# Low-half subtractions of a layer's projections moved from VectorE to GpSimd, with a new ScalarE order

**Profile.** One profiled execution on the slowest core, in us unless ns is written; L12 is line 12 of the kernel. 1 busy time (PEld: TensorE's weight loads), 2 busy tenths in 40 slices (PEclk: granted clock), 3 DMA queues, 4 the chain that ended last, 5 costly groups with the idle time before them and its releaser, 6 DMA issues.

```text
span 1099.3 us, 13888 instructions
## 1 busy us (share of the span) xinstructions
PE 1038.0 (94%) x4890; PEld 836.8 (76%) x4890; DVE 894.7 (81%) x903; ACT 640.1 (58%) x582; POOL 184.5 (17%) x186
## 2 busy tenths in 40 slices
PE   4898998999998999889999999999999999999966
PEld 2676676688886888878888888888888888888842
DVE  2767689986887446769999999999999999999937
ACT  5758788811113111436767677777777776767714
POOL 0110010000000000022632323231313132322300
PEclk9999999999999999989999999999999999999988
DMA  9820202324736332579999999999999999999449
GB/s 327 287 63 1 77 1 77 115 77 158 247 134 254 125 118 110 207 282 421 424 387 385 385 372 385 375 384 383 378 387 376 386 376 384 384 391 384 178 170 394
DMA packets 73869, 295.38 MB, mean 269 GB/s; under 512 B 12679, under 2 KB 47591, under 8 KB 61544
## 3 DMA queue, kind: packets, MB, share of 16 engines
q1 hardware_dynamic: 64024, 277.54, 66.8%
q0 software_dynamic: 9504, 16.80, 4.0%
q10 hardware_dynamic: 304, 0.57, 0.1%
HBM read 283.33 MB, written 29.36 MB: 284 GB/s over the span
## 4 chain that ended last, share of the span: by engine, by line
PE 62%; DVE 5%; DMA 5%; issue 1%; ACT 1%; SPq 0%; POOLq 0%; DVEq 0%; ACTq 0%
PE lat L741 11%; PE lat L743 11%; PE lat L742 11%; PE main L741 8%; PE main L742 8%; PE main L743 8%; PE main L1030 3%; PE b L1060 1%; DMA fin_y<-y_d 1%; DVE rows L1716 1%; DMA piece<-in_w_in 1%; PE b L913 1%; DMA m_d<-m_row 1%; DVE odd_sum L1716 1%; PE lat L906 1%
## 5 line engine op out<-in xcount | busy, mean ns | idle before, releaser
L1782 DVE TENSOR_TENSOR w_lo<-raw,w_hi 128x2048 fp32r<-128x2048 f32 x192 | 428.7, 2286 | 19.4 <-ACT w_hi L1328 19.4
L1328 ACT ACTIVATE w_hi<-raw 128x2048 fp32r<-128x2048 f32 x192 | 353.5, 1910 | 4.7 <-PE lat L743 4.5
L741 PE MATMUL lat<-w_hi,xT_hi 128*128 128x512 f32 x512 | 206.0, 402 | 2.6 <-DVE xT_lo L2019 2.6
L743 PE MATMUL lat<-w_hi,xT_lo 128*128 128x512 f32 x512 | 200.2, 391 | 0.0
L742 PE MATMUL lat<-w_lo,xT_hi 128*128 128x512 f32 x512 | 199.6, 390 | 0.0
L741 PE MATMUL main<-h_hi,ws_hi 128*128 128x512 f32 x320 | 128.9, 403 | 4.6 <-DVE ws_lo L1732 3.9
L674 POOL DMA_INDIRECT y_d<-y_e,id_now x32 | 67.6, 2112 | 349.4 <-DVE y_e L2034 347.3
L743 PE MATMUL main<-h_hi,ws_lo 128*128 128x512 f32 x320 | 125.2, 391 | 0.0
L742 PE MATMUL main<-h_lo,ws_hi 128*128 128x512 f32 x320 | 125.1, 391 | 0.0
L741 PEld LDWEIGHTS lat<-w_hi,xT_hi 128*128 128x128 f32 x512 | 96.5, 189 | 29.2 <-DVE w_lo L1782 7.7
L743 PEld LDWEIGHTS lat<-w_hi,xT_lo 128*128 128x128 f32 x512 | 96.1, 188 | 21.0
(11 more groups left out here) (310 smaller groups left out, 1545.8 us busy)
## 6 DMA issues: line engine op xcount, KB each, us to landing
raw<-in_exp_w_gate SPq DMA_DIRECT2D x32, 2048.0 KB, 13.0
raw<-in_exp_w_up SPq DMA_DIRECT2D x32, 2048.0 KB, 15.0
raw<-in_exp_w_down SPq DMA_DIRECT2D x32, 2048.0 KB, 14.5
piece<-in_ada_w SPq DMA_DIRECT2D x16, 1024.0 KB, 5.3
piece<-in_w_in SPq DMA_DIRECT2D x10, 1024.0 KB, 6.3
ada_buf<-in_ada_w SPq DMA_DIRECT2D x8, 1024.0 KB, 13.0
fin_y<-y_d SPq DMA_DIRECT2D x8, 1024.0 KB, 12.0
x_all<-in_x SPq DMA_DIRECT2D x2, 2048.0 KB, 11.3
```

Of the source, the lines that this page charges most:

```text
L741: pe.matmul(out_ap, a[0], b[0], start=first, stop=False)
L743: return pe.matmul(out_ap, a[1], b[0], start=False, stop=last)
L1328: act.activation(w_hi[k][:], raw[c.slot][:, UNIT * hf:UNIT * hf + UNIT], ACT.Copy).then_inc(S["hi_done"], 1)
L1782: dve.tensor_tensor(w_lo[k][:], raw[c.slot][:, UNIT * hf:UNIT * hf + UNIT], w_hi[k][:], ALU.subtract)\
```

**Old kernel.**

- measured, median of 3 runs: 1099.05 us (1098.83 to 1101.17)
- the profiled execution's own time: 1101.17 us
- its span in the profile: 1099.3 us
- TensorE matmul busy: 1038.0 us, 94%
- VectorE busy: 894.7 us, 81%
- ScalarE busy: 640.1 us, 58%
- GpSimd busy: 184.5 us, 17%
- mean granted TensorE clock: 0.982

**Computes.**

```python
xr_l, gr_l, v_l, bgt_l, cgt_l = jnp.split(h_lat @ w_in, splits, axis=-1)
...
a_l, b_l = rglru_coeffs(xc_l, rg_wa[di], rg_ba[di], rg_wx[di], rg_bx[di], rg_lambda[di])
hsum_l = hsum_l + linear_scan(a_l, b_l, h0, reverse)
...
y_rnn_l = jax.nn.gelu(gr_l, approximate=True) * hsum_l.astype(x.dtype)
y_conv_l = bgt_l * grid_short_conv(cgt_l * v_l, sc_conv_w, rows)
x = x + g1 * (jnp.concatenate([y_rnn_l, y_conv_l], axis=-1) @ w_out)
...
x = x + g2 * hier_moe(m_l, *moe_args).reshape(x.shape)
```

**Modification.** The 18 subtractions `lo2` to `lo19` and the eight `yl0` to `yl7` (the low halves of y, for the output projection) leave VectorE's program and go to GpSimd, which runs them in the order in which ScalarE makes the high halves. GpSimd's zeroing of `rows` keeps its wait for six finished tiles and now stands behind `lo6`. In ScalarE's order `post1 split3` (the evacuation of tile 1 from PSUM and the high half of tile 3's weights) move ahead of `si0 sr0 te0` (the first gates' sigmoids and coefficients), and `post9` moves ahead of `split11`. The order of what stays on VectorE is unchanged.

```diff
--- before.py
+++ after.py
@@ -80,18 +80,17 @@
 
 
 ACT_ORDER = order("""
-    post0 split2 si0 sr0 te0 post1 split3 si1 root0 sr1 te1 post2 split4 root1 sr2 te2 si2 post3 split5 root2 yhi0 si3
+    post0 split2 post1 split3 si0 sr0 te0 si1 root0 sr1 te1 post2 split4 root1 sr2 te2 si2 post3 split5 root2 yhi0 si3
     sr3 te3 post4 split6 root3 sr4 te4 si4 post5 split7 root4 yhi1 si5 sr5 te5 post6 split8 root5 sr6 te6 si6 post7 split9
-    root6 yhi2 si7 sr7 te7 post8 split10 root7 split11 post9 yhi3 split12 split13 yhi4 split14 yhi5 split15 post14
+    root6 yhi2 si7 sr7 te7 post8 split10 root7 post9 split11 yhi3 split12 split13 yhi4 split14 yhi5 split15 post14
     split16 post15 split17 split18 split19 yhi6 wo0 wo1 wo2 yhi7 wo3""")
 
 
 DVE_ORDER = order("""
-    cva0 cvb0 lo2 ix0 sq0 ix1 sc0 lo3 cva1 sq1 cvb1 lo4 sc1 yrnn0 sq2 ix2 lo5 sc2 yl0 ix3 cva2 sq3 cvb2 lo6 sc3 yrnn1 sq4
-    ix4 lo7 ada0 sc4 yl1 ix5 cva3 sq5 cvb3 lo8 sc5 yrnn2 sq6 ix6 lo9 ada1 sc6 yl2 ix7 ada2 sq7 lo10 sc7 lo11 yrnn3 v10
-    lo12 ada3 yl3 v11 lo13 ada4 ada5 b12 lo14 row0 row1 yl4 ada6 b13 lo15 row2 row3 yl5 ada7 ada8 lo16 row4 row5 ada9
-    lo17 ada10 row6 row7 ada11 v16 lo18 row8 row9 ada12 v17 lo19 row10 row11 ada13 ada14 b18 yl6 row12 row13 ada15 wo0
-    wo1 b19 yl7 row14 row15 wo2 wo3""")
+    cva0 cvb0 ix0 sq0 ix1 sc0 cva1 sq1 cvb1 sc1 yrnn0 sq2 ix2 sc2 ix3 cva2 sq3 cvb2 sc3 yrnn1 sq4 ix4 ada0 sc4 ix5 cva3
+    sq5 cvb3 sc5 yrnn2 sq6 ix6 ada1 sc6 ix7 ada2 sq7 sc7 yrnn3 v10 ada3 v11 ada4 ada5 b12 row0 row1 ada6 b13 row2 row3
+    ada7 ada8 row4 row5 ada9 ada10 row6 row7 ada11 v16 row8 row9 ada12 v17 row10 row11 ada13 ada14 b18
+    row12 row13 ada15 wo0 wo1 b19 row14 row15 wo2 wo3""")
 
 
 class Own:
@@ -627,9 +626,19 @@
                               allow_small_or_imprecise_dtypes=True))
             own.wait()
             pool.memset(ones_e[:], 1.0).then_inc(S["consts_set"], 1)
-            pool.wait_ge(S["m_hi"], 2)
-            pool.wait_ge(S["m_lo"], 1)
-            pool.tensor_tensor(ws_lo[1][:], tile_weights(1), ws_hi[1][:], ALU.subtract).then_inc(S["m_lo"], 1)
+            def low(n):
+
+                pool.wait_ge(S["m_hi"], n + 1)
+                if n == 1:
+                    pool.wait_ge(S["m_lo"], 1)
+                pool.tensor_tensor(ws_lo[n % 2][:], tile_weights(n), ws_hi[n % 2][:], ALU.subtract).then_inc(S["m_lo"], 1)
+
+            def y_low(tile):
+                pool.wait_ge(S["yhi_set"], tile + 1)
+                src = gelu_g[tile % 2] if tile < CT else conv_y[tile % 2]
+                pool.tensor_tensor(y_lo[tile][:], src[:], y_hi[tile][:], ALU.subtract).then_inc(S["ylo_set"], 1)
+
+            low(1)
             own.did(pool.memset(w_route[:], 0.0))
 
             pool.wait_ge(S["c_set"], 1)
@@ -640,8 +649,16 @@
                 pool.memset(t[:, CTX:LAT], 0.0).then_inc(S["pads_set"], 1)
             own.wait()
             pool.memset(gate_w[:], 0.0).then_inc(S["gatew_zero"], 1)
-            pool.wait_ge(S["main_done"], 6)
-            pool.memset(rows[:], 0.0).then_inc(S["rows_zero"], 1)
+            for name, n in ACT_ORDER:
+                if name == "split":
+                    low(n)
+                    if n == 6:
+
+                        pool.wait_ge(S["main_done"], 6)
+                        pool.memset(rows[:], 0.0).then_inc(S["rows_zero"], 1)
+                elif name == "yhi":
+                    y_low(n)
+
 
             def gather(b, first):
                 if not first:
@@ -1725,17 +1742,6 @@
                 w, at = divmod(a * PIECE, D)
                 dve.tensor_copy(rows[:, w, at:at + PIECE], (b7, b6)[a % 2][:, 0:PIECE]).then_inc(S["row_set"], 1)
 
-            def low(n):
-
-                dve.wait_ge(S["m_hi"], n + 1)
-                dve.wait_ge(S["m_lo"], n)
-                dve.tensor_tensor(ws_lo[n % 2][:], tile_weights(n), ws_hi[n % 2][:], ALU.subtract).then_inc(S["m_lo"], 1)
-
-            def y_low(tile):
-                dve.wait_ge(S["yhi_set"], tile + 1)
-                src = gelu_g[tile % 2] if tile < CT else conv_y[tile % 2]
-                dve.tensor_tensor(y_lo[tile][:], src[:], y_hi[tile][:], ALU.subtract).then_inc(S["ylo_set"], 1)
-
             def out_low(i):
                 dve.wait_ge(S["wo_hi_s"], i + 1)
                 dve.tensor_tensor(wo_lo[:, 2 * i:2 * i + 2, :].rearrange("p j n -> p (j n)"),
@@ -1743,7 +1749,7 @@
                                   wo_hi[:, 2 * i:2 * i + 2, :].rearrange("p j n -> p (j n)"), ALU.subtract).then_inc(S["wo_lo_s"], 1)
 
             run = {"wo": out_low, "cva": conv_first, "cvb": conv_second, "sq": one_less, "ix": i_times_x, "sc": scan, "yrnn": y_rnn, "v": conv_v, "b": conv_b,
-                   "ada": ada2, "row": row_out, "lo": low, "yl": y_low}
+                   "ada": ada2, "row": row_out}
             for name, *at in DVE_ORDER:
                 run[name](*at)
```

**After the run.** The kernel now needs 0.77% more time.

The changed kernel takes 1110.96 us (median of 8 runs, 1107.47 to 1113.87), beside 1100.5 us for the kernel before in the same comparison. The ratio is 1.0077, with a 95% interval of 1.0056 to 1.0096, so it is slower, by about 8.5 us. The profiled execution of the changed kernel has a span of 1106.8 us, 7.5 us more than before.

A forecast was written before the change was run, and what follows sets the result against it. TensorE was taken to bound the stretch: -4.9 - 3.9 - 1.6 - 1.0 + 2.4 + 1.5 = -7.5 us, one taken back for waits that only move, so -6.5 us: 1092.5 us, between 1088.0 and 1099.0 us.

The forecast's parts named there:

- what the move costs VectorE: Gated projection tiles to output projection: work leaving VectorE counts only where TensorE waited; GpSimd's subtraction takes 2.39 instead of 1.20 us.
- the last modulation piece: At the output projection: VectorE arrives about 3 us earlier; its release starts the load for the third wo piece.
- The rival: VectorE and GpSimd hinder each other in SBUF: 26 pairs, 31 us added, about a quarter passed on, 1107 us; slower 0.12.
- The 3.0 us wait at tile 3: Projection tiles: the larger part of TensorE's 3.9 us of ws_lo waits, all counted as won back.
- its clock dip: After the 3 us ws_lo wait: granted clock 0.92 over 20 us, 1.6 us counted as won back.
- the 0.9 us wait for another ws_lo: Projection tiles: the smaller part of TensorE's 3.9 us of ws_lo waits, all counted as won back.
- The evacuation and split ahead of the first gates: First gates, ScalarE's order: TensorE lacks a gate result for 2.44 us, plus perhaps 1.5 us of lowered clock.
- the 4.9 us at wo_lo: Output projection: TensorE's wait for wo_lo, the whole 4.9 us expected back.
- The clock dip behind it: After the wo_lo wait at the output projection: lowered clock, an estimated 1 us counted as won back.

**Why the prediction was wrong.**

The forecast was 1092.5 us; the kernel took 1110.96 us. The main cause is that GpSimd's subtractions hold up VectorE. With GpSimd's subtractions replaced by writes of about the same length that read nothing, and nothing else altered, the changed kernel went from 1.0077 to 0.9922 of the time before, 0.0155 or some 17 us; with ScalarE's old order the same edit was worth 0.0126, some 14 us (1103.78 to 1089.69 us). GpSimd's busy time (249 to 251 us) and the instructions of VectorE were the same in each pair. The zeros that the writes leave do not speed TensorE up: from 240 to 260 us, with no wait, it makes 90 matmuls at the full clock in the kernel before and in the one with memsets and the old order. ScalarE's new order comes second: on top of the move it costs 0.0069 (1.0077 against 1.0008 with the old order put back).

**The step that failed: what the move costs VectorE.** The prediction said that what leaves VectorE counts only where TensorE waited for it, and its sum has no term for VectorE being held by GpSimd. It priced the subtraction on GpSimd, 2.39 us, as late arrival only. In the trace 24 of the 26 moved subtractions catch a VectorE instruction that starts while they run, and that one does not end until GpSimd's has: 2.62 us instead of 0.48, 3.57 instead of 1.50, a scan 2.72 instead of 0.69. This adds 50.3 us to VectorE, 2.1 us for each caught, against the 31.7 us taken off. VectorE's busy time rose from 894.7 to 913.3 us. It was to arrive at the last modulation piece about 3 us earlier and arrived some 6 us later (its last one-input product there starts at 337.24 us, 331.08 us before).

The Trainium skill has this rule, in "SBUF — State Buffer", section "Who interferes with whom": a VectorE instruction with two inputs in SBUF contends with a GpSimd instruction that reads SBUF, not with one that only writes, and the shared ports are an exclusive lock. By that rule nearly all of this VectorE program was exposed. The trace agrees: the two-input instructions were held by the subtractions, and stayed at 0.48 us through memsets. The same section has VectorE's two-port modes, which a single-input tensor_scalar can enter, contend with GpSimd too; the 128x1024 tensor_scalar took 2.83 us instead of 0.75 us where it met a subtraction at 251 us, and 1.42 us where it met a memset at 227 us in the kernel with memsets and the old order.

**The rival was named, and its time was near by luck.** The prediction's own way to a slower kernel was this one, at 1107 us, with a chance of 0.12: each of 26 pairs holds VectorE for GpSimd's 2.39 us in place of its own 1.2 us, 31 us more VectorE time in all, and a quarter of that is passed on, 8 us. The measured net is 18.6 us (50.3 added, 31.7 taken off), and the kernel is 8.5 us slower, nearly half of it: too much time for VectorE and too small a share cancelled. It also took VectorE to be 90 per cent busy there; from 38 to 345 us it is busy 243.5 of 307 us, 79%, and from 160 to 220 us 56.3 of 60 us, 94%. Put the other way, the memsets took some 42 us off VectorE and 14 to 17 us off the time, a third or more.

**Where it came to the path.** Three subtractions between 164 and 184 us held VectorE for 2.1 us each. So the gates of the last channel group waited 4.4 us for their input, the convolution xc, instead of 0.9 us, and the clock there averaged 0.91 instead of 1.00 over 180 to 200 us, so mostly 2.4 GHz with a spell at 1.2 GHz. Three more were held between 203 and 221 us, and the last y_rnn product (the output of the recurrent heads) came at 231.63 us instead of 226.34 us. The evacuation of tile 9 from PSUM waits for it:

```profile
232.95 1.02 ACT L1300 ACTIVATE conv_u<-main 128x1024 f32<-128x1024 f32 x1 [7.25 <-DVE gelu_g L1676]
233.87 1.05 ACT L1208 ACTIVATE ws_hi<-piece 128x1024 fp32r<-128x1024 f32 x1
...
235.00 2.34 POOL L634 TENSOR_TENSOR ws_lo<-piece,ws_hi 128x1024 fp32r<-128x1024 f32 x1 [14.42 <-ACT ws_hi L1208]
```

In the new order tile 11's high half stands behind that evacuation, so ScalarE's wait for VectorE, the high half and GpSimd's subtraction run one after another, and TensorE waited 4.3 us for the ws_lo, again with a lower clock (0.92 over 220 to 240 us). The prediction had not looked at what the evacuation of tile 9 waits for. With the old order put back tile 11 waited 3.1 us, for the evacuation itself; with memsets in place of the subtractions it did not wait in either order. So this wait too comes mainly from the held VectorE.

**What held.** The 3.0 us wait at tile 3 and its clock dip went, as did the 0.9 us wait for another ws_lo (3.9 us together). The evacuation and split ahead of the first gates were priced at 2.4 us plus 1.5 us of lowered clock; the wait was 2.3 us, and the clock averaged 0.95 over 26 us and 0.97 over the next 14, a loss of 1.7 us. Of the 4.9 us at wo_lo only 2.0 us came back with real subtractions, since the sums and the wo_lo work were themselves late; without the holds all of it did. The clock dip behind it, counted at 1 us, did go: 0.91 over 345 to 365 us before, which is 1.8 us, and 1.00 after. By the starts of the same matmuls in both traces, the first tiles come out even (118.70 us against 118.77 us: what the first gates cost, tile 3 gave back), and behind the xc wait TensorE is 3.8 us late (208.91 us against 205.12 us). Then come -0.9 us at tile 10, +4.3 + 1.6 us at tile 11 and -0.7 us in the wait just ahead of the output projection (0.44 us instead of 1.09 us). That is 8.1 us, beside 8.3 us in the trace.

**What ScalarE's order did.** Alone, with the subtractions on VectorE, it made no difference (0.9999, 0.9972 to 1.0025): its 2.3 us at the first gates are paid back at tile 3. On top of the move, where tile 3 waits in neither order, it costs. Putting the old order back brought the gate matmuls behind tile 3 forward by 4.1 us (114.57 us instead of 118.70 us) and the output projection by 4.4 us, and the ratios differ by 0.0069, some 7.6 us, or 4 to 11 us with both intervals, so the 4.4 us of the traces lie within what the times allow. The profiled execution with the old order took 1107.68 us, beside a median of 1103.78 us, and needed 623.9 us for the expert stage, 2.2 us more than the changed kernel's, with no change there. Where that comes from is left open.

Without the holds the forecast's gain was there. With the change's own new order and memsets the ratio was 0.9922, some 8.6 us faster, where 6.5 us were forecast. With the old order it was 0.9882 (0.9834 to 0.9930), 1089.69 us. These versions leave the low halves at zero, so they price the mechanism and are no usable kernels.

**What to carry to other kernels.**

Before work moves from VectorE to GpSimd, ask not only who waits for the result but what VectorE will run meanwhile: if those are instructions with two SBUF inputs and the moved one reads SBUF, VectorE can lose nearly GpSimd's whole, longer time for each. Here 31.7 us lifted cost 50.3 us. Pure writes (memsets) cost VectorE far less here, some 8 us; subtractions of SBUF tiles should go to GpSimd only where VectorE is idle, as the two at 80 and 129 us were, or stay. And where an engine's order is altered, look up what the step moved ahead waits for: it now delays everything behind it.

**What the runs showed of the hardware that was not expected.**

- The hold is not symmetric in cost. GpSimd's subtractions took 2.34 to 3.56 us, at most 1.2 us more than the 2.34 to 2.41 us with VectorE idle, where the VectorE instructions under way took 0.35 to 2.29 us; a VectorE instruction of 0.48 us took 2.6 us.
- Scans are held as well: 128x256 took 2.72 us instead of 0.69 us. A scan of 128x1024 beside GpSimd's memset of rows at 152.52 us kept its 2.35 us.
- A run of zero-writing memsets of 2560 elements a partition takes GpSimd about as long as one two-input subtraction of 1024 (0.96 + 0.96 + 0.53 us against 2.34 us), and the 26 runs of them cost VectorE some 8 us of busy time (871.3 us against 863.0 us, which is 894.7 less 31.7) instead of 50.3 us.
